# Spare products on TensorE ahead of the turn of each attention unit

### Which function is being tuned?

```python
p_slc = masked_softmax(s_slc, smask)          # s_slc = q . ks, causal
o_slc = p_slc @ v_slc
p_win = masked_softmax(q . kw, wmask)         # causal, WINDOW = 512 = SEQ
o_win = p_win @ v_win
out = gates[0] * o_cmp + gates[1] * o_slc + gates[2] * o_win
```

### Which lines change?

Ahead of the turn of each unit PE now waits for the bank first, then issues spare products, and then waits for the exponential. A spare product takes one half of the mask tile as weights (128 x 128) and the whole mask tile as the moving operand (256 columns), in fp32r, and writes the first 256 columns of the bank that the turned probabilities go to; the transposes overwrite what they need of it. A unit of tile 0 gets 12 spare products, of tile 1 nine, of tile 2 six and of tile 3 three.

```diff
+        def paced(t):
+            return 3 + 3 * (NT - 1 - t)
...
                     b, t, h = units[u]
-                    pe.wait_ge(sem("at_exp"), u + 1)
                     v = u - 2
                     if v >= 0:
                         pe.wait_ge(sem(f"at_stored{v % 2}"), v // 2 + 1)
+                    for _ in range(paced(t)):
+                        nc.tensor.matmul(PS[:, 2 + u % 2, 0:2 * P], MASKr[:, 0, :], MASKr.rearrange("p s n -> p (s n)"),
+                                         start=True, stop=True)
+                    pe.wait_ge(sem("at_exp"), u + 1)
                     for j in range(t + 1):
                         last = nc.tensor.transpose(PS[:, 2 + u % 2, j * P:(j + 1) * P], EX[:, u % 2, j * P:(j + 1) * P], ident)
                     last.then_inc(sem("at_turned"), 1)
```

### What does the profiler show before the change?

One profiled execution on the slowest core, in us unless ns is written; L12 is line 12 of the kernel. 1 busy time (PEld: TensorE's weight loads), 2 busy tenths in 40 slices (PEclk: granted clock), 3 DMA queues, 4 the chain that ended last, 5 costly groups with the idle time before them and its releaser, 6 DMA issues.

```text
span 2519.4 us, 30192 instructions
## 1 busy us (share of the span) xinstructions
PE 2441.6 (97%) x11184; PEld 2007.5 (80%) x11184; DVE 1515.4 (60%) x2591; ACT 929.3 (37%) x1361; POOL 812.5 (32%) x572
## 2 busy tenths in 40 slices
PE   7999999999999999989999999999999999999996
PEld 6877676788888788877888888888888788888885
DVE  4366664455553557746697765554222588888887
ACT  4352223433333543544332333343222333333332
POOL 0030000000000000000005878787772476666652
PEclk9995656999999999999999999999999999999998
DMA  5314243255532222213336666557866799999994
GB/s 208 85 54 128 87 139 103 76 194 190 169 102 95 76 92 76 68 59 134 109 113 152 149 145 144 126 118 181 225 146 225 277 369 363 350 363 352 357 355 138
DMA packets 211251, 434.08 MB, mean 172 GB/s; under 512 B 54113, under 2 KB 104305, under 8 KB 210609
## 3 DMA queue, kind: packets, MB, share of 16 engines
q1 hardware_dynamic: 94896, 276.96, 32.7%
q0 software_dynamic: 65456, 94.56, 14.3%
q10 hardware_dynamic: 50768, 60.82, 7.0%
HBM read 369.22 MB, written 63.05 MB: 172 GB/s over the span
## 4 chain that ended last, share of the span: by engine, by line
PE 94%; DVE 2%; ACT 2%; DMA 1%; issue 1%; POOL 0%; DVEq 0%; SPq 0%; ACTq 0%
PE PS L272 26%; PE PS L273 26%; PE PS L274 26%; PE PS L1942 3%; PE PS L2019 2%; PE PS L2006 1%; PE PS L2072 1%; PE PS L2172 1%; PE PS L1945 1%; PE PS L416 1%; PE PS L2150 1%; PE PS L1977 1%; PE PS L422 1%; DMA RAW<-in_w_in 1%; PE PS L1934 1%
## 5 line engine op out<-in xcount | busy, mean ns | idle before, releaser
L267 DVE TENSOR_TENSOR WL<-RAW,WH 128x1024 fp32r<-128x1024 f32 (+1 forms) x414 | 506.2, 1224 | 614.6 <-ACT WH L261 594.0
L272 PE MATMUL PS<-HH,WH 128*128 128x512 f32 x1696 | 665.1, 392 | 9.7 <-DVE HL L433 8.2
L273 PE MATMUL PS<-HL,WH 128*128 128x512 f32 x1696 | 660.1, 389 | 0.0
L274 PE MATMUL PS<-HH,WL 128*128 128x512 f32 x1696 | 660.0, 389 | 0.0
L807 POOL DMA_INDIRECT gates<-A,PLACE x256 | 436.8, 1706 | 330.0 <-DVE PLACE L1679 206.4
L261 ACT ACTIVATE WH<-RAW 128x1024 fp32r<-128x1024 f32 (+1 forms) x414 | 435.0, 1051 | 267.3 <-PE PS L274 230.2
L272 PEld LDWEIGHTS PS<-HH,WH 128*128 128x128 f32 x1696 | 318.5, 188 | 81.1 <-DVE HL L433 11.1
L274 PEld LDWEIGHTS PS<-HH,WL 128*128 128x128 f32 x1696 | 318.3, 188 | 66.1
L273 PEld LDWEIGHTS PS<-HL,WH 128*128 128x128 f32 x1696 | 318.5, 188 | 64.1
L272 PE MATMUL PS<-WH,WGH 128*128 128x512 f32 x768 | 299.2, 390 | 5.0 <-DVE WGL L1732 4.3
L274 PE MATMUL PS<-WH,WGL 128*128 128x512 f32 x768 | 298.8, 389 | 0.0
(11 more groups left out here) (333 smaller groups left out, 2775.6 us busy)
## 6 DMA issues: line engine op xcount, KB each, us to landing
RAW<-in_peer_u SPq DMA_DIRECT2D x128, 512.0 KB
RAW<-in_peer_v SPq DMA_DIRECT2D x128, 512.0 KB
RAW<-in_w_ada SPq DMA_DIRECT2D x48, 512.0 KB
A<-gates ACTq DMA_DIRECT2D x32, 768.0 KB
A<-acts ACTq DMA_DIRECT2D x32, 768.0 KB
RAW<-in_ffn_up SPq DMA_DIRECT2D x44, 512.0 KB
gates<-A POOLq DMA_DIRECT2D x16, 1024.0 KB, 5.8
acts<-GATE SPq DMA_DIRECT2D x64, 256.0 KB
```

What stands on the lines that cost most here:

```text
L267: nc.vector.tensor_tensor(WLr[:, slot(c), 0:w], RAW[:, slot(c), 0:w], WH[:, slot(c), 0:w], ALU.subtract).then_inc(sem("low_done"), 1)
L272: nc.tensor.matmul(out, L[0], R[0], start=first, stop=False)
L273: nc.tensor.matmul(out, L[0], R[1], start=False, stop=False)
L274: return nc.tensor.matmul(out, L[1], R[0], start=False, stop=last)
```

### How fast was the old version?

| what | value |
|---|---|
| median of 3 runs | 2522.03 us |
| profiled execution | 2521.17 us, span 2519.4 us |
| PE busy | 2441.6 us, 97% of the span |
| DVE busy | 1515.4 us, 60% |
| ACT busy | 929.3 us, 37% |
| share of the chain that ended last | PE 94% |
| mean granted TensorE clock | 0.953 |
| granted clock by slice of 63 us, 189 to 441 us | 0.58, 0.60, 0.53, 0.66 |
| masks of the units (L1945) | 64, from 176.7 to 424.2 us |

### What did the forecast say?

The prediction took TensorE at its lower clock level to bound the attention units. It summed 2522 - 84 (real work) + 55 (spare products) + 5 (new waits) - 5 (idle time filled) = 2493 us, range 2473 to 2518.

### Faster or slower?

New time over old: 0.9952, so close to no change.

The changed kernel takes 2505.94 us (median of 19 runs, 2500.72 to 2526.93) against 2521.21 us for the kernel before on the same chips (median of 19, 2516.34 to 2528.78). The ratio is 0.9952, 95% interval [0.9939, 0.9966], so it is faster by 12 us by the ratio and 15 us by the medians. The forecast was 2493 us, 28 to 29 us faster.

A forecast was written before the change was run, and what follows sets the result against it.

The forecast's parts named there:

- The cause: Attention units: TensorE is busy throughout two long stretches at 1.2 GHz, hardly waiting for the exponential; the change raises the clock.
- the twelve products in each unit of the first tile: Twelve products in a row, 2.6 us even at the lower level, raise the clock; the last tile's three hold it.
- The saving of 84 us: Real work in the two long half-clock stretches, 183 us, shrinks by the ratio 0.54 to 99 us, 84 less.
- The price of the spare products, 55 us: 480 added products in the attention units cost about 55 us at full clock, 102 us at half.
- New waits, 5 us: Attention units: 5 us put on new waits, with VectorE's work and the maxima that each unit waits for in view.
- products that fall into idle time, 5 us: Attention units: added products that fall into time PE idled anyway take 5 us off the sum.
- VectorE was expected to be pressed: VectorE, busy 104 of the 183 us, would have to do that in some 145, beside the maxima units wait for.
- All added products lie on the path: All 480 added products lie in PE's own order, hence on the path.
- The way to slower: Clock stays at 1.2 GHz, 102 us on the path less some 10 idle: about 2614 us; slower by over 0.2%: 0.13.

### Why the prediction had the cause and the direction right, and the size wrong

**The cause: right.** The prediction said that PE was bound by its own work at half clock, without waiting for the exponential, and that the change could only act by raising the clock. The measured outcome, 12 to 15 us faster (2505.94 against 2521.21 us), comes from that: the granted clock went from 0.50 to 1.00 in the stretch from 324 to 412 us, and the real work of the attention stage (PE's time from the first mask to the end of the stage, less the spare products and idle time) from 242.8 to 158.0 us. With the new order of the waits but no spare product, the kernel took 2521.97 us and the clock was at 0.50 again, so the gain comes from the spare products. The Trainium skill, in "TensorE: Matmul & The Clock Gate", section "What's actually happening", says that "the default state is throttled, and activity releases the throttle". This case's traces agree with the second half, since the added products raised the clock. They also show that an engine can be busy without a gap and stay at the lower level: before, PE had an instruction under way for the whole 95 us from 205 to 300 us, and the clock was 0.50 throughout.

The prediction laid the rise of the clock on the twelve products in each unit of the first tile. With these left out it rose as well, behind two groups of nine in the second tile.

**The saving of 84 us: right in sum.** The forecast scaled 183 us of half clock by 0.54; measured are 84.8 us. It is partly luck that the numbers agree so closely. The units that fell into the 183 us gained 78.5 us (187.0 to 108.5 us of real work) and the others some 6 us, which the forecast did not count. And the clock was not full everywhere: it was 0.63 from 235 to 260 us. There, PE multiplies the scores of the compressed attention, 64 x 32 operands in short products (L1980), between nine spare ones (L2008). The timeline of the changed kernel, where L1945 is the scores of the units and L1948 their mask:

```profile
243.53 2.27 PE L2008 MATMUL PS<-MASK 128*128 128x256 f32 x9
...
246.90 1.22 PE L1945 MATMUL PS<-A,HL_scratch 64*128 64x256 f32 x2
...
248.45 3.62 PE L1980 MATMUL PS<-MISC,HL_scratch 64*128 64x32 f32 x16
252.00 2.29 PE L2008 MATMUL PS<-MASK 128*128 128x256 f32 x9
...
255.33 0.91 PE L1945 MATMUL PS<-A,HL_scratch 64*128 64x384 f32 x2
256.17 0.33 PE L1948 MATMUL PS<-MASK 128*128 128x128 f32 x1
256.43 1.97 PE L1980 MATMUL PS<-MISC,HL_scratch 64*128 64x32 f32 x16
```

The same 16 products take 3.62 us at 248.45 and 1.97 us at 256.43, once the clock is up. With twice as many spare products PE ran at a granted clock of 1.00 from 235 to 260 us, and the real work of the stage fell by another 8.4 us.

**The price of the spare products, 55 us: this is the step that failed.** It was the number of products times the distance of two starts at full clock, 480 x 0.1155 us. Measured are 67.8 us. The distance itself was right: 480 more products cost 55.4 us, 0.1154 us each. What was left out is that they do not come as one run at full clock. Each group has a transition to the instruction behind it: twelve take 1.48 us at full clock and three 0.41 us, 0.06 to 0.09 us more than their distances add up to, in 64 groups some 5 us. Another 4.7 us are six groups between 209 and 260 us that ran while the clock was low (12.2 us together, the same groups at full clock 7.5 us). The last 2 to 3 us are in groups beside other work. The clearest of the six stands behind a wait of PE for ScalarE, which neither kernel avoids; timeline of the changed kernel, idle time before it in brackets (L1959 turns values for the compression, L2008 is the spare products, L2012 the turn, L2025 the product with the values, L1945 the scores):

```profile
209.40 0.46 PE L1959 MATMUL PS<-CON,HH_scratch 64*128 64x64 f32 x4 [2.96 <-ACT HH_scratch L931]
209.79 2.12 PE L2008 MATMUL PS<-MASK 128*128 128x256 f32 x12
211.71 0.41 PE L2012 MATMUL PS<-CON,A 128*128 128x128 f32 x1
211.92 0.53 PE L2025 MATMUL PS<-A 128*128 128x64 f32 x2
212.38 0.79 PE L1945 MATMUL PS<-A,HL_scratch 64*128 64x128 f32 x2
```

The twelve take 1.92 us here (209.79 to 211.71), and those of the next unit 2.67 us. Because the net gain is a difference of two large terms, 12.8 us in one of them takes nearly half of it: -84.8 + 67.8 - 0.7 leaves 17.7 us saved in the stage where 29 were expected. Some 2 us more are lost outside the stage, for a reason that no run shows.

**New waits, 5 us, against products that fall into idle time, 5 us: both came, smaller, and nearly cancelled.** The new waits are 2.0 us, all for the exponential, in units of the third tile. Timeline of the changed kernel (L2012 is the turn, L917 the exponential, idle time in brackets):

```profile
273.73 0.55 PE L2012 MATMUL PS<-CON,A 128*128 128x128 f32 x3 [0.97 <-ACT A L917]
...
280.52 0.55 PE L2012 MATMUL PS<-CON,A 128*128 128x128 f32 x3 [0.87 <-ACT A L917]
```

Waits of the kernel before shrank by 2.6 us: one of 1.07 us for the exponential is gone, and one of 3.60 us for ScalarE became 2.96 us, two of 1.04 and 1.00 us for VectorE became 0.66 and 0.63 us, and one of 0.12 us is gone. VectorE was expected to be pressed, with 183 us shrunk to some 145. The units that fell into them took some 163 us in the changed kernel. VectorE was busy 55.7 of the 88 us from 324 to 412 us, and PE did not wait once there. Idle time of PE in the stage went from 13.0 to 12.3 us.

**"All added products lie on the path": right, and it is what limits the change.** Doubling them cost 41.6 us. By tile, from scores to scores, in units without other work beside them:

| tile | before, half clock | changed, full clock | spare products in it | net |
|---|---|---|---|---|
| 0 | 1.68 us | 2.43 us | 1.48 us | +0.75 us |
| 1 | 2.74 us | 2.63 us | 1.13 us | -0.11 us |
| 2 | 3.82 us | 2.80 us | 0.77 us | -1.02 us |
| 3 | 4.88 us | 2.99 us | 0.41 us | -1.89 us |

The units of the first tile lose and those of the last two pay for them. Yet the first tile's products can't be dropped for a clear gain: without them the kernel took 2507.23 us, because the clock is then lower in part of the stage, its real work costs 12.6 us more, and it waits 3.3 us more.

**The way to slower was real, but not with this number of products.** The prediction put it at 2614 us if the clock never rose. With 256 products in place of 480 it rose for a part of the stage only, and the kernel took 2558.73 us.

### What carries over to other kernels?

Read the granted clock beside the busy time: a stage in which the engine is 100% busy at 0.50 can be made shorter by work that does nothing, but its gain is a difference, real work at half clock less real work at full clock less the price of the filler, and each term has to be sized in place, group transitions and the stretches that stay cold included. Filler costs nearly its full length as soon as the clock is up (960 products in place of 480: 41.6 us more), and where it fails to raise the clock it costs almost twice that and brings little. The total does not tell which: 288 products took 2507 us and 256, in shorter groups, 2559 us. So try several amounts and several ways to spread them on the chip before trusting one.

### What did the runs show that had not been expected?

- Half the filler was worse than none and than all: 2559 us against 2522 and 2506 us.
- The units of the last tile ran at either level, with or without spare products. In the kernel before, with none, four of them in a row began at full clock (scores at 302.88, 305.50, 310.22 and 312.83 us took 1.12 us each); it was at half behind a wait of 1.04 us, full again at 319.21 us, and at half behind a wait of 1.00 us. With two spare products a unit, in the kernel with 256 of them, it was at half in the last units of the stage.
- The time of the changed kernel varies more than that of the kernel before: 26 us from the lowest to the highest of 19 runs against 12 us (15 us in the 19 runs taken beside the experiments). It goes with the mean granted clock, 0.986 to 0.988 in the runs under 2502 us and 0.975 in the run of 2526.93 us. The Trainium skill, in "TensorE: Matmul & The Clock Gate", section "What's actually happening", calls the number of products issued before the clock rises run-variable; the spread here fits that, though no run isolates it.
